# Decoder trunk with expert retrieval on one core: the next tile's work rows dealt over the gather groups by a load table instead of evenly

## The chip, the cores and the metric

The kernel runs on one core of a Trainium2 chip. The metric is device time in microseconds of one execution of the whole program. Differences of a few microseconds matter here, so times are given to a tenth.

## The reference, cut to what matters

Two layers, each a token mixer and then a retrieval over 16384 experts. The mixer joins an attention, a pooling and a state-space branch. The retrieval picks 128 experts (8 heads, 16 each) for every token and uses one row of `u_tab` and one of `v_tab` for each pick:

```python
for l in range(DEPTH):                       # 2 layers
    x = mixer_sublayer(x, ...)               # attention, pooling, S5 scan, output projection
    x = x + peer_ffn(rms_norm(x, g2), ...)   # routing, then:
# peer_ffn, per token, 8 heads x 16 picks:
u_sel = u_tab[ee]; v_sel = v_tab[ee]                       # 128 rows of 1024 floats each
act = gelu(einsum('td,tkd->tk', h, u_sel))
out = einsum('tk,tkd->td', gates * act, v_sel)
```

The sequence has 256 tokens, handled as two tiles of 128, so there are four steps: layer 0 tile 0, layer 0 tile 1, layer 1 tile 0, layer 1 tile 1 (steps 0 to 3 in the code, `n`).

## The kernel before

**Gathers.** Each step gathers 128 expert rows per token, one pick for all 128 tokens at a time: one indirect DMA from POOL's queue (L552) brings 128 rows of 8 KB (the u row and the v row side by side) into one of 13 buffers called `slot`. Four gathers make a group (`quad` in the code), and a step has 32 groups, numbered 0 to 31; "group 14 of step 0" holds gathers 14.0 to 14.3 here.

**What is done with a gather.** DVE multiplies the u half with the activations and sums it up (L1276, the "dots", one instruction a gather). When the four dots of a group are done, ACT applies gelu and gate and writes a small diagonal matrix for each gather (L866, L873, L882, together called "weigh"). PE then multiplies that diagonal with the v half and adds into PSUM (L1650, called "the additions" here; the trace counts 32 matmuls a group). Only then is the slot free: gather number E waits on POOL's queue for the additions of gather E-13. Gather 14.1 therefore waits for the first gather of group 11, and in general gather q.1 waits for the additions of group q-3.

**The other work.** While step n gathers, the kernel also computes what the next step needs: the mixer of the next tile and its routing (the top-16 searches that give the indices). This work is cut into stages with names, and tables of work rows (`MIX0`, `MIX`, `MIX1`, `ROUTES`) list stages that go together. The stages that matter below: `normA`, `normT` (RMS norm and its transposes), `u`, `p`, `f` (input projections, PE L1339, L1348, L1356), `bu`, `scan`, `backA`, `backB`, `y` (the state-space branch; `y` is 16 small matmuls, L1420 and L1421, that need what `backB` wrote), `qkv`, `att0` to `att4` with `max` and `nrm` (attention, two heads a row: logits on PE at L1462 to L1464, maximum on DVE at L1149, exponential on ACT at L776, normalisation on DVE at L1141 and L1142, transpose on PE at L1517, product with V at L1528), `mixp` (L1560), `merge`, `out0` to `out3`, `x1`, `h2T`, `route0` to `route7`, and `tab4` to `tab7`, which are tensor operations on POOL.

**The order.** `script()` (L112) writes one list, `ORDER`, and every engine walks through the same list and emits its own part of each entry; nothing is reordered later. For a group it writes `open`, then the work rows dealt to the group, then `close`. The engines use these marks differently:

- POOL issues the group's four gathers at `open`.
- DVE does the group's dots at `open`, so before the group's work rows.
- ACT does the group's weigh at `close`, so after its part of the work rows.
- PE does at `close` the additions of the group before (`add_last`), so after its part of this group's work rows.

So the additions of group 11 stand on PE behind the work row of group 12. Each engine is in order: what waits holds up all that is behind it.

**Other queues.** SP's queue loads weight chunks of 1.05 to 1.15 MB into a ring of two; a chunk is asked for when PE has used the chunk two before it. The loads and their order stay, and they move with the rows that use the chunks.

Of the kernel before, what the change touches and what calls it, by code (L numbers as in the profile page):

```python
# [42 lines left out]
QUADS = PICKS // GRP  # L43
# [65 lines left out]
ROUTES = tuple((f"route{h}",) for h in range(1, PH))  # L109


def script():  # L112

    order = [("mix", s, 0) if type(s) is str else ("mix",) + s for s in MIX0]
    for n in range(STEPS):
        if n == 0:  # L120

            rows = [(1, r) for r in ((), ("qkn",), ("qkT", "v"))]
            rows += [(0, r) for r in ROUTES[1:]] + [(1, r) for r in MIX1]
        else:
            rows = [(n + 1, r) for r in MIX + ROUTES] if n + 1 < STEPS else []
        at = 0
        for quad in range(QUADS):
            order.append(("open", n, quad))
            if quad == 0 and n:
                order.append(("mix", "drain", n - 1))  # L130
            done = at
            while at < len(rows) * (quad + 1) // QUADS:
                step, row = rows[at]
                order += [("mix", s, 2 if s[:3] == "tab" or s == "bT" else step) for s in row]
                at += 1
            order.append(("close", n, quad))
            for step, row in rows[done:at]:

                order += [("mix", "soft" + s[5:], step) for s in row if s[:5] == "route"]
    return order + [("open", n, QUADS), ("close", n, QUADS), ("mix", "drain", STEPS - 1)]  # L140


ORDER = script()


# [1641 lines left out]
```

How the kernel before makes its waits and increments, by code:

```python
        @block.sync  # L458
# [10 lines left out]
            sp.dma_start(tabp[:, :], tabs[0]).then_inc(S["tab_in"], 16)  # L469
            sp.dma_start(sml[:, SMALL_FIRST:], small[0, :, SMALL_FIRST:]).then_inc(S["rest_in0"], 16)
            for i in range(6):
                chunk(CH_Q + i)
            sp.dma_start(xs[:, 1, :], x[1]).then_inc(S["x_in1"], 16)
            for i in (2, 0, 1, 3):
                chunk(CH_OUT + i)
            for c, (n, i) in enumerate(RING):
                if n == 1 and RING[c - 1][0] == 0:
                    sp.wait_ge(S["bT_ready"], 1)
                    sp.dma_start(tabp[:, :], tabs[1]).then_inc(S["tab_in"], 16)
                if n == 2 and RING[c - 1][0] == 1:
                    sp.wait_ge(S["routed"], 2 * PH)
                    sp.dma_start(sml[:, 0:SMALL_FIRST], small[1, :, 0:SMALL_FIRST]).then_inc(S["small_in1"], 16)
                    sp.dma_start(sml[:, SMALL_FIRST:], small[1, :, SMALL_FIRST:]).then_inc(S["rest_in1"], 16)
                if c == 1:
                    sp.wait_ge(S["s_ready"], 1)
                    sp.wait_ge(S["chunk_used"], uses(0, CH_OUT + 2))
                if c >= 2:
                    sp.wait_ge(S["chunk_used"], uses(*RING[c - 2]))
# [3 lines left out]
                for half in range(2):  # L494
                    cols = slice(half * 512, half * 512 + 512)
                    sp.wait_ge(S["drained"], 2 * n + half + 1)
                    sp.dma_start(out[n - 2, :, cols], xs[:, n % 2, cols]).then_inc(S["out_written"], 16)
```

## Time and profile before

| | before |
|---|---|
| median of 3 runs | 1567.14 us (1565.43 to 1570.59) |
| the profiled execution | 1569.86 us, of which the span from first to last instruction is 1568.1 us |
| busy: PE, DVE, ACT, POOL | 68%, 69%, 35%, 40% of the span |
| moved by DMA | 623.52 MB, mean 398 GB/s |
| granted TensorE clock, mean | 0.822 of full speed |

No engine is busy for much more than two thirds of the span. The 16 DMA engines are: leaving out the beginning and the last few microseconds they move about 421 GB/s almost throughout.

### The profile page before, as it was taken

The numbers are of one execution on the slowest core, as the hardware profiler recorded it, in microseconds if no ns is written. First come the engines' busy times: TensorE is split into PE (matmuls) and PEld (weight loads), VectorE is DVE, ScalarE is ACT, GpSimd is POOL, SyncE is SP. The second block draws the span as 40 slices with busy tenths as digits, with TensorE's granted clock in tenths as the row PEclk, the third lists the DMA queues.
The fourth block names the chain that finished last, engine by engine and source line by source line (L and its number), as shares of the span: only waits on it lengthen the run. The fifth ranks groups of instructions, "written<-read, shape, count | busy, mean of one in ns | idle before, by whom it ended". The sixth has DMA issues, their size and how long they took to land. (4 is left out here: it accounts for less than half of the span.)

```text
span 1568.1 us, 19501 instructions
## 1 busy us (share of the span) xinstructions
PE 1068.1 (68%) x6868; PEld 552.9 (35%) x6868; DVE 1088.3 (69%) x2496; ACT 552.8 (35%) x1677; POOL 633.1 (40%) x580
## 2 busy tenths in 40 slices
PE   8899645884864776677686566698587555555664
PEld 6676411431642333332463143343164211111111
DVE  7766999554899786564689858466489965445545
ACT  4433442442333432352344431354234432222222
POOL 1025334442683543443343434434234344554441
PEclk9999877888888878788798788978788787777668
DMA  9259999899999999999999999999999999999996
GB/s 380 79 192 422 421 421 422 337 422 422 412 421 399 393 421 421 421 421 421 391 422 421 421 421 422 420 420 421 422 413 421 421 419 422 421 421 422 421 421 275
DMA packets 86210, 623.52 MB, mean 398 GB/s; under 512 B 9952, under 2 KB 9952, under 8 KB 11104
## 3 DMA queue, kind: packets, MB, share of 16 engines
q0 software_dynamic: 73728, 536.90, 82.7%
q1 hardware_dynamic: 12384, 85.37, 13.3%
q8 instruction: 54, 0.88, 0.2%
q14 instruction: 44, 0.36, 0.1%
HBM read 621.19 MB, written 1.05 MB: 397 GB/s over the span
## 5 line engine op out<-in xcount | busy, mean ns | idle before, releaser
L552 POOL DMA_INDIRECT slot<-experts,idx x512 | 594.8, 1162 | 888.7 <-PE psum L1650 696.0
L1276 DVE CUSTOM_DVE_ANT_0 slot<-slot,h 128x1024 f32<-128x1024 f32 x512 | 617.1, 1228 | 387.6 <-DMA slot<-experts,idx 356.7
L1650 PE MATMUL psum<-slot,diag 64*64 64x512 f32 x4080 | 593.8, 731 | 322.3 <-ACT diag L882 319.1
L1650 PEld LDWEIGHTS psum<-slot,diag 64*64 64x64 f32 x4080 | 173.7, 164 | 688.4 <-ACT diag L882 369.4
L866 ACT ACTIVATE ge<-ge 128x4 f32<-128x4 f32 x129 | 26.5, 206 | 483.4 <-DVE ge L1276 482.5
L1611 PE MATMUL psum<-hT,ring 128*128 128x128 f32 x1024 | 139.4, 302 | 29.8 <-DMA ring<-weights 24.2
L1611 PEld LDWEIGHTS psum<-hT,ring 128*128 128x128 f32 x1024 | 135.5, 217 | 32.8 <-issue 25.7
L882 ACT ACTIVATE diag<-cst,ge 128x64 f32<-128x64 f32 x510 | 136.3, 337 | 5.6 <-PE psum L1650 1.4
L866 ACT ACT_TABLE_LOAD x54 | 69.3, 1283 | 179.9 <-DVE ge L1276 176.3
L873 ACT ACTIVATE ge<-ge,gate 128x1 f32<-128x1 f32 x512 | 109.1, 283 | 4.2
L1584 PE MATMUL psum<-ring,work 128*128 128x512 f32 x96 | 51.0, 680 | 12.8 <-DVE work L1167 12.8
L1406 PE MATMUL psum<-ring,hT 128*128 128x256 f32 x192 | 48.1, 407 | 6.0 <-DVE work L916 6.0
L1406 PEld LDWEIGHTS psum<-ring,hT 128*128 128x128 f32 x192 | 38.1, 204 | 19.0 <-DVE work L916 8.0
L1276 DVE DVE_READ_ACCUMULATOR2_ANT ge<- 128x1 f32 x512 | 42.1, 82 | 0.0
L860 ACT ACT_TABLE_LOAD x30 | 38.5, 1283 | 0.5
L845 ACT COPY work<-psum 128x256 f32<-128x256 f32 x32 | 11.9, 373 | 70.4 <-PE psum L1611 68.7
L1584 PEld LDWEIGHTS psum<-ring,work 128*128 128x128 f32 x96 | 19.8, 217 | 44.1 <-issue 28.6
L1620 PE MATMUL psum<-ring,work 128*128 128x128 f32 x128 | 23.3, 306 | 12.8 <-ACT work L845 8.2
L1620 PEld LDWEIGHTS psum<-ring,work 128*128 128x128 f32 x128 | 17.1, 194 | 37.8 <-issue 29.0
L1595 PE MATMUL psum<-cst,h 128*128 128x128 f32 x32 | 7.0, 390 | 31.5 <-DVE h L1187 31.5
L1420 PE MATMUL psum<-work,sml 128*32 128x128 f32 x64 | 4.9, 386 | 31.8 <-DVE carry L1078 31.8
L1462 PE MATMUL psum<-kT,qT 64*128 64x256 f32 (+1 forms) x48 | 19.4, 493 | 8.1 <-DVE kT L1122 8.1
(270 smaller groups left out, 1093.2 us busy)
## 6 DMA issues: line engine op xcount, KB each, us to landing
ring<-weights SPq DMA_DIRECT2D x32, 1152.0 KB
ring<-weights SPq DMA_DIRECT2D x28, 1024.0 KB
slot<-weights SPq DMA_DIRECT2D x12, 1024.0 KB, 21.5
slot<-experts,idx POOLq DMA_INDIRECT x512
sml<-small SPq DMA_DIRECT2D x2, 1160.0 KB, 10.2
xs<-x SPq DMA_DIRECT2D x2, 512.0 KB, 14.7
out<-xs SPq DMA_DIRECT2D x4, 256.0 KB
cst<-consts SPq DMA_DIRECT2D x1, 564.5 KB, 5.9
```

Of the source, the lines that this page charges most:

```text
L552: pool.indirect_dma_start(out=slot[:, place(E), :], out_offset=None, in_=src, in_offset=bass.IndirectOffsetOnAxis(ap=idx[:, n % 2, e:e + 1 ...
L860: told(act.activation(bs[:, 1, :], bs[:, 0, :], ACT.Exp, bias=rs[:, 0:1], accum_out=rs[:, 1:2]), "gexp_ready")
L866: told(act.activation(ge[:, 1, G % 2, :], ge[:, 0, G % 2, :], ACT.Gelu_apprx_tanh), "gelu_ready")
L873: ins = act.activation(ge[:, 2, G % 2, i:i + 1], ge[:, 1, G % 2, i:i + 1], ACT.Copy, scale=gate[:, n % 2, e:e + 1])
L882: act.activation(diag[:, d % DIAGS, :], c_("fold"), ACT.Copy, scale=ge[:, 2, G % 2, i:i + 1]).then_inc(S["diag_ready"], 1)
L1276: ins = dve.tensor_tensor_reduce(u, u, h2[:, n % 2, :], 1.0, 0.0, ALU.mult, ALU.add, d[:, i:i + 1])
L1406: ins = pe.matmul(bank[:, (i % 2) * 256:(i % 2) * 256 + 256], hT_(n)[:, k, :], c[:, k, :], start=(k == 0), stop=(k == KD - 1))
L1462: pe.matmul(o, qT[rows, t, h // 2, :], kT[rows, h // 2, 0:w], start=True, stop=False)
L1584: ins = pe.matmul(out_at(n)[:, half, :], merged(n, k), c[:, (k % 2) * D + half * 512:(k % 2) * D + half * 512 + 512], start=(k == (4 if n ...
L1611: ins = pe.matmul(PB[:, 2 + h % 2, i * P:i * P + P], c[:, k, i * P:i * P + P], hT[:, k, :], start=(k == 0), stop=(k == KD - 1))
L1620: ins = pe.matmul(PB[:, 2 + h % 2, 256 + i * P:256 + i * P + P], qTs[:, h % 2, i * P:i * P + P], raw[:, KD * 256 + i * P:KD * 256 + i * P ...
L1650: ins = pe.matmul(acc[HALF * half:HALF * half + HALF, i, :], diag[rows, d % DIAGS, :], slot[rows, place(E), D + half * 512:D + half * 512 ...
```

## The change

The dealing rule in `script()` is replaced. Before, a group's share was a count of rows: after group q, `len(rows) * (q + 1) // 32` rows had been dealt. Now each row has a load, one plus a number for each of its stages from the table `LOAD`, and a row is dealt to group q when the dealt loads with it do not exceed (q + 1)/32 of the sum. The order of the rows stays; only the groups change, so what moves is each row's place among the dots, the weighs and the additions.

```diff
+LOAD = {"normA": 4, "normT": 4, "u": 4, "p": 4, "cum": 1, "bu": 6, "scan": 8, "backA": 4, "backB": 4, "y": 3, "z": 1,
+        "glu": 2, "qkn": 3, "qkT": 3, "qkv": 3, "att": 2, "max": 1, "nrm": 2, "sq": 1, "merge": 6, "out": 4, "x1": 4,
+        "h2T": 2, "rp": 4, "route": 9}
+def load(row):
+    return 1 + sum(LOAD.get(stage.rstrip("0123456789") if stage not in LOAD else stage, 0) for stage in row)
...
-        at = 0
+        at, total, dealt = 0, sum(load(row) for _, row in rows), 0
...
-            while at < len(rows) * (quad + 1) // QUADS:
+            while at < len(rows) and (dealt + load(rows[at][1])) * QUADS <= total * (quad + 1):
                 step, row = rows[at]
+                dealt += load(row)
```

Which rows land in which group, where it differs and matters below:

| group | step 0, before | step 0, now | steps 1 and 2, before | steps 1 and 2, now |
|---|---|---|---|---|
| 0 | (none) | qkn | drain | drain, normA |
| 1 | qkn | qkT v | normA | normT |
| 2 | qkT v | route2 | normT | u, p, f, cum, cm |
| 3 | route2 | route3 | u | bu |
| 4 | route3 | (none) | p, f, cum, cm | (none) |
| 5 to 11 | route4 ... backA | the same | bu ... qkv5 | one group or two earlier up to backB, then y at 9 as before |
| 12 | backB | backB, y, z | qkT v | att0 |
| 13 | y, z | glu, pool | att0 | att1, mixp and att2 |
| 14 | glu, pool | att0, att1, mixp | att1, mixp | att3 |
| 15 | att0, att1, mixp | att2 | att2 | att4, sq |
| 16 | att2 | att3 and att4, sq | att3 | merge |
| 19 | merge | out1 and out2 | out0 | out3, x1 |
| 22 to 29 | out2 ... route4 | empty at 22, 27 | out3, x1 ... route5 | empty at 21, 25, 28 |
| 30 | route5, tab7 | route6 | route6 | route6 |
| 31 | route6 and route7 | route7 | route7 | route7 |

PE in step 0, from the matmuls of `bu` (L1389 before, L1400 now) on. First before, then now; `slot,diag` are the additions, 16 a group in this listing, and `work,sml` and `work,ncim` are the first matmuls of `y`.

```order
L1389 MATMUL psum<-uT,bT 128x128 x16
L1650 MATMUL psum<-slot,diag 64x512 x64
L1420 MATMUL psum<-work,sml 32x128
L1421 MATMUL psum<-work,ncim 32x128
L1420 MATMUL psum<-work,sml 32x128
```

```order
L1400 MATMUL psum<-uT,bT 128x128 x16
L1661 MATMUL psum<-slot,diag 64x512 x48
L1431 MATMUL psum<-work,sml 32x128
L1432 MATMUL psum<-work,ncim 32x128
L1431 MATMUL psum<-work,sml 32x128
```

Four groups of additions (8 to 11) stood ahead of `y`; now three do, and the additions of group 11 stand behind it.

PE in step 2, from the rows of `att1` on, first before and then now: `cst,work` are the transposes (L1517, now L1528), `kT,qT`, `cT,cM` and `cst` the logits, `work,V` the product with V, `h,sml` is `mixp`.

```order
L1528 MATMUL psum<-work,V 64x128 x4
L1560 MATMUL psum<-h,sml 128x128 x2
L1650 MATMUL psum<-slot,diag 64x512 x16
L1517 MATMUL psum<-cst,work 128x128 x4
L1462 MATMUL psum<-kT,qT 128x256
```

```order
L1539 MATMUL psum<-work,V 64x128 x4
L1571 MATMUL psum<-h,sml 128x128 x2
L1528 MATMUL psum<-cst,work 128x128 x4
L1473 MATMUL psum<-kT,qT 128x256
L1474 MATMUL psum<-cT,cM 128x256
```

The additions that stood between `att1` and the transposes of `att2` are gone from there; they now follow `att2`'s last matmul.

PE at the opening of step 1, first before and then now: `ring,hT` with 8 matmuls is `p`, `hT,sml` is `f`, `uT,bT` is `bu`.

```order
L1348 MATMUL psum<-ring,hT 128x256 x8
L1356 MATMUL psum<-hT,sml 8x128 x8
L1650 MATMUL psum<-slot,diag 64x512 x16
L1389 MATMUL psum<-uT,bT 128x128 x16
L1650 MATMUL psum<-slot,diag 64x512 x16
```

```order
L1350 MATMUL psum<-hT,ring 128x128 x16
L1359 MATMUL psum<-ring,hT 128x256 x8
L1367 MATMUL psum<-hT,sml 8x128 x8
L1661 MATMUL psum<-slot,diag 64x512 x16
L1400 MATMUL psum<-uT,bT 128x128 x16
```

Before, `u` had additions between itself and `p`; now `u`, `p` and `f` run as one stretch ahead of one group's additions.

## Rows read from the trace of the kernel before

**Rows 1.** The page: busy DMA in 40 slices, and POOL's DMA queue

```profile
DMA  9259999899999999999999999999999999999996
...
q0 software_dynamic: 73728, 536.90, 82.7%
```

**Rows 2.** Stretches: length, busy time of engines, granted clock, DMA share, GB/s

```profile
290.00:310.00 20.00, 20.00 (x117) 10.51 (x116) 11.32 (x25) 11.31 (x31) 7.22 (x7) 0.78 0.68 256
485.00:535.00 50.00, 26.53 (x200) 11.92 (x204) 46.99 (x119) 20.09 (x59) 22.19 (x17) 0.78 0.95 381
765.00:785.00 20.00, 17.78 (x135) 12.41 (x134) 15.24 (x47) 7.51 (x26) 8.75 (x8) 0.88 0.93 362
...
295.00:296.00 1.00, 1.00 (x8) 0.67 (x5) 0.73 (x5) 0.89 (x3) 0.00 (x0) 0.50 0.26 107
```

**Rows 3.** Timeline of POOL, gathers 14.0, 15.1, 17.0, 17.1: start, length, idle before

```profile
247.06 1.21 POOL L552 DMA_INDIRECT slot<-experts,idx  x1 [0.30 <-issue]
...
270.32 1.28 POOL L552 DMA_INDIRECT slot<-experts,idx  x1 [6.35 <-PE psum L1650]
...
282.11 0.94 POOL L552 DMA_INDIRECT slot<-experts,idx  x1 [0.30 <-issue]
298.91 1.77 POOL L552 DMA_INDIRECT slot<-experts,idx  x1 [15.86 <-PE psum L1650]
```

**Rows 4.** Timeline of PE in step 0: additions of 11, `y`, additions of 12, of 14

```profile
254.90 5.07 PE L1650 MATMUL psum<-slot,diag 64*64 64x512 f32 x32 [9.71 <-ACT diag L882]
...
266.14 0.68 PE L1420 MATMUL psum<-work,sml 128*32 128x128 f32 x8 [6.17 <-DVE carry L1078]
...
268.03 5.33 PE L1650 MATMUL psum<-slot,diag 64*64 64x512 f32 x32
...
296.62 4.69 PE L1650 MATMUL psum<-slot,diag 64*64 64x512 f32 x32
```

**Rows 5.** Waits of DVE from 191 to 277: total, times, longest

```profile
DVE slot L1276 <- DMA slot<-experts,idx: 0.5, 1, 0.5
```

**Rows 6.** Timeline of DVE: last dots of groups 6 and 15, end of `backB`

```profile
190.03 1.23 DVE L1276 CUSTOM_DVE_ANT_0 slot<-slot,h 128x1024 f32<-128x1024 f32 x1 [0.46 <-DMA slot<-experts,idx]
...
265.91 0.17 DVE L1078 COPY carry<-work 128x8 f32<-128x8 f32 x1
...
284.74 1.23 DVE L1276 CUSTOM_DVE_ANT_0 slot<-slot,h 128x1024 f32<-128x1024 f32 x1 [1.26 <-DMA slot<-experts,idx]
```

**Rows 7.** Timeline of step 2: last dots of groups 13, 14, additions behind `att1`, `att2`

```profile
1027.74 1.23 DVE L1276 CUSTOM_DVE_ANT_0 slot<-slot,h 128x1024 f32<-128x1024 f32 x1 [1.23 <-DMA slot<-experts,idx]
...
1036.70 3.66 PE L1650 MATMUL psum<-slot,diag 64*64 64x512 f32 x32
...
1037.67 1.23 DVE L1276 CUSTOM_DVE_ANT_0 slot<-slot,h 128x1024 f32<-128x1024 f32 x1 [1.25 <-DMA slot<-experts,idx]
1038.09 1.61 POOL L552 DMA_INDIRECT slot<-experts,idx  x1 [0.87 <-PE psum L1650]
...
1049.52 5.41 PE L1650 MATMUL psum<-slot,diag 64*64 64x512 f32 x32
```

**Rows 8.** Timeline of step 1: last dot of group 14, additions behind `att2`

```profile
662.69 1.23 DVE L1276 CUSTOM_DVE_ANT_0 slot<-slot,h 128x1024 f32<-128x1024 f32 x1 [1.26 <-DMA slot<-experts,idx]
...
672.08 4.70 PE L1650 MATMUL psum<-slot,diag 64*64 64x512 f32 x32
```

**Rows 9.** Timeline of step 0: last dot of group 17, additions behind `att4`

```profile
311.73 1.28 DVE L1276 CUSTOM_DVE_ANT_0 slot<-slot,h 128x1024 f32<-128x1024 f32 x1 [1.08 <-DMA slot<-experts,idx]
...
321.26 6.01 PE L1650 MATMUL psum<-slot,diag 64*64 64x512 f32 x32
```

**Rows 10.** Timeline at step openings: additions of group 0, then `u` and `p`

```profile
516.62 5.62 PE L1650 MATMUL psum<-slot,diag 64*64 64x512 f32 x32 [17.63 <-ACT diag L882]
...
900.36 6.67 PE L1339 MATMUL psum<-hT,ring 128*128 128x128 f32 x32 [3.72 <-DVE hT L916]
...
910.55 3.72 PE L1348 MATMUL psum<-ring,hT 128*128 128x256 f32 x16
```

**Rows 11.** Timeline of DVE: the write of the indices while `tab7` runs on POOL

```profile
454.64 6.61 DVE L1245 SCALAR_TENSOR_TENSOR idx<-ex 128x16 uint32<-128x16 f32 x1
```

## The prediction

> **What bounds the kernel now.** I read the slices of the page first. DMA stands at 9 in nearly every slice once the gathers have begun, and POOL's queue alone moves 536.90 MB in 512 gathers [rows 1]. That is 1.049 MB a gather, or 2.49 us at the 421 GB/s of a full stretch. The number of bytes is fixed, and after the start nothing but DMA is full for long. So the time after the start is bytes over rate plus the time in which DMA has nothing to do, and the change can act only on the latter; I call such a time a dry spell.
>
> The view by stretches then finds the dry spells. A full stretch has a share of 1.01. From 290 to 310 it is 0.68, so 0.33 x 20 = 6.6 us are missing; from 485 to 535 0.06 x 50 = 3.0 us; from 765 to 785 0.08 x 20 = 1.6 us [rows 2]. About 0.4 us more is scattered. All together 11.6 us: no dealing of rows can win more.
>
> Then the timeline says what a dry spell comes from. POOL issued gather 17.0 at 282.11 and 17.1 only at 298.91, after 15.86 us idle, released by the additions [rows 3]. Those additions (group 14) began at 296.62 [rows 4], behind the row with att0 and att1 in group 15, which needs DVE work after that group's dots. The last of these dots began at 284.74, having waited for its landing, and ended at 285.97 [rows 6]. So the chain took 10.65 us from the end of the dots to the additions and 2.29 to the issue. The spell began at about 295, where the share has fallen to 0.26 [rows 2]; 6.6 us later, at 301.6, DMA was back, 2.7 after the issue. The last gather of group 15 lies five gathers ahead of 17.0, so it landed at 295 - 12.45 = 282.55, and DVE was through with it 3.4 us later.
>
> This gives a budget. From the end of a group's dots, if DVE keeps up with the landings, DMA has 12.45 - 3.4 = 9.05 us until it is dry. The additions behind that group's rows, the issue and the restart must fit in. A row whose PE work hangs on DVE work of the same group needs 10.65 + 2.29 + 2.7 = 15.65 us, and 15.65 - 9.05 is the 6.6 again. A row whose PE work hangs only on earlier groups has a group more, 9.96 us.
>
> **The change, part by part.** No instruction is added or removed, and the bytes are the same; SP's loads and POOL's tables move with their rows. What counts is where two rows now share a group, so that PE waits for DVE's part of the first ahead of its additions.
>
> *backB and y in group 12 of step 0.* y needs what backB writes at 265.91, and its matmuls begin at 266.14; the additions of group 11 began at 254.90, well ahead of that [rows 4, 6]. Now they stand behind y and begin where group 12's additions began before, at 268.03 [rows 4]. Queued behind them is gather 14.1, which then goes out at 270.32 as 15.1 did [rows 3], and DMA restarts at 273.0. The queue then holds nothing after 14.0, issued at 247.06 [rows 3]. It landed twelve gathers (29.9 us) ahead of the dry point at 295, at 265.1. That is a spell of 7.9 us. It presumes that DVE reaches backB no earlier than before. qkn, qkT, route2 and route3 do move one group forward, but the last dot of group 6 waited 0.46 us for its landing [rows 6], which takes away any lead won earlier, and after it DVE waits no more until 277 [rows 5]. I keep 6 to 9.
>
> *att0 and att1, group 14 of step 0.* With 14.1 restarted at 273.0 the last gather of group 14 lands at 280.5, and DVE again keeps up with the landings; so the same budget holds, 6.6 at the clock of 1.2 GHz that was granted there. At 2.4 GHz the chain from dots to additions is 1036.70 - 1028.97 = 7.7 and the issue 1.4 [rows 7], in all 11.8, so 2.8 dry. I take the middle, 4.7.
>
> *att3 and att4, group 16 of step 0.* From dots (313.01) to att4's additions (321.26) it is 8.25 [rows 9], so 13.25 at most, or 4.2 dry. About half was ACT doing another group's weigh first, which now comes after: 2.1, bounds 0 and 4.2.
>
> *att1 and att2, group 13 of steps 1 and 2.* They shared no group before. In step 2 the chain is 7.7 at 2.4 GHz and 1049.52 - 1038.90 = 10.6 at 1.2 [rows 7], the same spell as in step 0: 4.7, bounds 2.8 and 6.6. In step 1 the tile has half the keys, and 672.08 - 663.92 = 8.2 [rows 8] gives 13.2, so 4.1 at most; I take 2.5, from 0.
>
> *Openings.* The 3.0 us at 485 to 535 came with two routes ahead of the first dots of step 1. One route now stands a group earlier, and group 27 is empty, so DVE comes earlier against the landings. Against that, normA in group 0 puts ACT's norm ahead of its weigh, so the additions that began at 516.62 come later, and u and p (6.67 and 3.72) and f run in one stretch ahead of one group's additions [rows 10]. I take 1.5 for both openings, bounds 0 and 6: nothing if the lead covers it; the long stretch less the lead of one empty group otherwise.
>
> *The rest.* x1, h2T and rp follow each other as before, so the 1.6 at 765 and the scattered 0.4 stay: 2.0, bounds 1 and 3. out1 and out2 in one group need no DVE work of their own group, and the empty groups have no cost. Step 3 has no rows.
>
> Sum after: 7.9 + 4.7 + 2.1 + 2.5 + 4.7 + 1.5 + 2.0 = 25.4 us against 11.6, so 13.8 more. The profiled execution took 1569.9, 2.7 above the median of the runs; so 1583.7 for it, and 1581 as a median.
>
> At DVE's port the traces give one price: the write of the indices took 6.61 us, from 454.64 to the end of tab7's work on POOL [rows 11]. It is not in the sum, since tab7 meets one route's row now as before. The Trainium skill ("SBUF — State Buffer", Who interferes with whom) says that a DVE instruction with two SBUF inputs contends with a GpSimd instruction that reads SBUF, and that the one that comes second waits for the whole of the other. By that rule the cost depends on which DVE instruction tab5 to tab7 meet at their new places; the row agrees, and the case is the third rival.
>
> **The rivals.**
> - *Dry spells come from DVE's backlog, and an even load removes them.* DVE was without a wait from 191 to 277 [rows 5], just ahead of the largest spell. If that decides, all spells but the 2.0 go: 1569.9 - 9.6 = 1560.3, or 1557.5 as a median. Against it: the last dot of group 15 waited 1.26 us for its landing [rows 6], so there was no backlog when the spell's chain began. It decides the case if chains behind caught-up dots leave DMA fed. The Trainium skill ("Perfetto Trace Analysis", Optimization Strategy) advises to interleave regimes with different most-contended engines, which is what an even load does; by that advice the time falls as in this rival, and no run here shows it yet.
> - *The lead won early is kept.* If DVE carries 8 us from groups 1 to 4 to backB, the first term falls away: 13.8 - 7.9 = 5.9, so 1573. The 0.46 us wait in group 6 speaks against it.
> - *The opening of step 1 gets worse.* If tab6 and tab7 hold DVE for another 6.61 us [rows 11] and the long stretch finds no lead, the openings cost 6 and not 1.5: 1585.5, or more with the slow clock in all the att rows, up to 1593.
> - *No change.* The first term absent and every att chain at 2.4 GHz: 13.8 - 7.9 - 1.9 - 2.1 - 1.9 = 0, so 1567.
>
> **How the numbers follow.** My forecast 0.55 (1573 to 1592), backlog 0.08, lead kept 0.15, opening 0.15, no change 0.07. The likeliest gives 1581. The low bounds of all terms sum to 14.6 (3 us more than now, 1570), the high bounds to 39.4 (27.8 more, 1595). The range 1570 to 1594 leaves out the backlog case, no change and some of the edge. A measurement here tells a change of 0.3%, 4.7 us, from none. Slower: my forecast, the opening and nearly all of lead kept, 0.83; within 0.3%: no change and the rest of lead kept, 0.09; faster: 0.08.
>
> **What would show it.** In the trace after, POOL idles about 20 us before 14.1 in step 0, the stretch 260 to 275 has a DMA share far under 1.01 and the additions of group 11 start behind y. Steps 1 and 2 each show a new spell near group 15 and the one before step 1 shrinks. I am wrong if DMA stays full through group 14 of step 0, or if gather 15.1 in step 2 goes out less than 6 us after the dots of group 13 (9.05 less the restart).

## The result and the profile after

| | before | after |
|---|---|---|
| median | 1567.56 us (1565.43 to 1570.59, 4 runs) | 1584.37 us (1582.40 to 1586.68, 4 runs) |
| the profiled execution | 1569.86 us, span 1568.1 | 1584.8 us, span 1583.0 |
| granted TensorE clock, mean | 0.822 | 0.823 |

The changed kernel takes 1.0109 times as long, with a 95% interval of 1.0097 to 1.0121: 16.8 us more by the medians, 14.9 by the spans. I had predicted 1581.

The page after still has DMA at 9 nearly everywhere. Behind the start the 8s are the slices to look into. A slice is 39.6 us, so they lie at 237 to 317 (two), 633 to 673 and 1029 to 1069; before had one, at 274 to 314 [rows 1].

```profile
DMA  9159998899999999899999999989999999999997
```

The stretches of the changed kernel; columns as in [rows 2] (length, busy time of PE, PE's weight loads, DVE, ACT and POOL, granted clock, DMA share, GB/s). The first three lines are the stretches that [rows 2] shows for before.

```profile
290.00:310.00 20.00, 20.00 (x120) 10.25 (x118) 11.96 (x26) 11.94 (x33) 8.81 (x7) 0.83 0.65 251
485.00:535.00 50.00, 27.16 (x176) 13.53 (x168) 44.41 (x118) 19.21 (x52) 17.57 (x16) 0.80 1.01 417
765.00:785.00 20.00, 14.19 (x112) 10.87 (x116) 17.66 (x63) 8.15 (x25) 6.76 (x7) 0.91 1.02 423
260.00:275.00 15.00, 9.33 (x100) 4.96 (x104) 11.65 (x21) 3.16 (x12) 4.23 (x4) 0.68 0.46 173
320.00:330.00 10.00, 8.76 (x73) 3.96 (x66) 4.74 (x7) 8.15 (x22) 6.56 (x8) 0.96 0.91 319
665.00:675.00 10.00, 10.00 (x52) 4.69 (x53) 6.16 (x14) 4.96 (x16) 3.88 (x2) 0.63 0.50 181
1040.00:1055.00 15.00, 13.75 (x63) 6.81 (x63) 7.59 (x18) 7.13 (x22) 3.43 (x2) 0.62 0.48 183
```

What is missing to a share of 1.01, times the length, is the dry time, as in the prediction (a share is rounded to 0.01, so 0.1 us in 20; it is a mean over 16 DMA engines, so a dry time can also mean that some of them stood still while others went on). The sum goes from 11.6 to 29.5 us:

| place | before | predicted after (bounds) | measured after |
|---|---|---|---|
| backB and y, group 12 of step 0 (260 to 275) | 0 | 7.9 (6 to 9) | 8.2 |
| att0 and att1, step 0 (290 to 310) | 6.6 | 4.7 (2.8 to 6.6) | 7.2 |
| att3 and att4, step 0 (320 to 330) | 0 | 2.1 (0 to 4.2) | 1.0 |
| att1 and att2, step 1 (665 to 675) | 0 | 2.5 (0 to 4.1) | 5.1 |
| att1 and att2, step 2 (1040 to 1055) | 0 | 4.7 (2.8 to 6.6) | 8.0 |
| openings (485 to 535) | 3.0 | 1.5 (0 to 6) | 0 |
| the rest (765 to 785, scattered) | 2.0 | 2.0 (1 to 3) | 0 |
| sum | 11.6 | 25.4 | 29.5 |

That is 17.9 more dry time for a span that is 14.9 longer. The gap lies at the two ends. The first gather goes out 1.0 us earlier (101.92 against 102.89 on POOL's timeline), and in the last 28 us of the span DMA is busier: the stretches 1540 to 1568 of before and 1555 to 1583 of after have shares of 0.53 and 0.59, another 1.7 us. 17.9 - 1.0 - 1.7 = 15.2.

Now the places. First POOL, gathers 14.0, 14.1, 16.0 and 16.1 of step 0 (start, length, idle before and its releaser), which answer to [rows 3]:

```profile
247.54 1.08 POOL L563 DMA_INDIRECT slot<-experts,idx  x1 [0.81 <-issue]
269.85 1.77 POOL L563 DMA_INDIRECT slot<-experts,idx  x1 [21.23 <-PE psum L1661]
...
281.56 0.94 POOL L563 DMA_INDIRECT slot<-experts,idx  x1 [0.30 <-issue]
297.42 1.76 POOL L563 DMA_INDIRECT slot<-experts,idx  x1 [14.93 <-PE psum L1661]
```

POOL idles 21.23 us before 14.1, released by the additions. PE in the same time (`y`, the additions of group 11, the transposes of att0 inside the shared group, the additions of group 13), which answer to [rows 4]:

```profile
265.67 0.68 PE L1431 MATMUL psum<-work,sml 128*32 128x128 f32 x8 [19.19 <-DVE carry L1089]
267.56 4.69 PE L1661 MATMUL psum<-slot,diag 64*64 64x512 f32 x32
286.34 1.20 PE L1528 MATMUL psum<-cst,work 128*128 128x128 f32 x4 [5.66 <-DVE work L1153]
295.13 4.56 PE L1661 MATMUL psum<-slot,diag 64*64 64x512 f32 x32
```

PE stood still for 19.19 us, waiting for the carry of backB, with the additions of group 11 ready behind `y`. Before, they began at 254.90 [rows 4]. And DVE, which ends backB at 265.62 and the dots of group 14 at 284.48 (answers to [rows 6]):

```profile
265.45 0.17 DVE L1089 COPY carry<-work 128x8 f32<-128x8 f32 x1
283.25 1.23 DVE L1287 CUSTOM_DVE_ANT_0 slot<-slot,h 128x1024 f32<-128x1024 f32 x1 [2.80 <-DMA slot<-experts,idx]
```

The chain of att0 and att1 is 295.13 - 284.48 = 10.65 us, then 297.42 - 295.13 = 2.29 to the issue: both the same as before to the hundredth, one group earlier.

The spell of step 2, from the end of the dots of group 13 (a timeline of all engines; ACT's row is the load of the table for the exponential):

```profile
1036.92 1.23 DVE L1287 CUSTOM_DVE_ANT_0 slot<-slot,h 128x1024 f32<-128x1024 f32 x1 [1.25 <-DMA slot<-experts,idx]
1038.68 1.28 ACT L787 ACT_TABLE_LOAD   x1 [4.24 <-DVE att_s L1160]
1041.25 1.28 PE L1528 MATMUL psum<-cst,work 128*128 128x128 f32 x4 [5.46 <-DVE work L1153]
1042.47 1.22 PE L1473 MATMUL psum<-kT,qT 64*128 64x256 f32 x2
1048.98 4.80 PE L1661 MATMUL psum<-slot,diag 64*64 64x512 f32 x32
1051.27 1.77 POOL L563 DMA_INDIRECT slot<-experts,idx  x1 [17.28 <-PE psum L1661]
```

PE is done with att1 and idles 5.46 us until DVE has att1's normalisation, which DVE does behind its dots. Then PE runs at 1.2 GHz: the granted clock is 0.50 from 1042.5 to 1049, and a pair of logit matmuls takes 1.22 us. The additions begin 1048.98 - 1038.15 = 10.8 us after the dots. Step 1 has the same picture, with 6.82 us of idle time, a granted clock of 0.50 from 664 to 668, additions 668.37 - 660.28 = 8.1 us after the dots, and the issue again 2.29 later, at 670.66:

```profile
663.08 0.99 PE L1528 MATMUL psum<-cst,work 128*128 128x128 f32 x2 [6.82 <-DVE work L1153]
668.37 5.66 PE L1661 MATMUL psum<-slot,diag 64*64 64x512 f32 x32
```

### The profile page after: what moved, and what is told of

Read it like the earlier page. It is cut to its first block and busy times, and to the rows that moved or that the text cites. A ratio compares the mean times of both kernels' runs of the same rounds, so it can differ in the third digit from the quotient of the medians.

```text
span 1583.0 us, 19498 instructions
## 1 busy us (share of the span) xinstructions
PE 1062.3 (67%) x6868; PEld 551.5 (35%) x6868; DVE 1086.6 (69%) x2496; ACT 547.0 (35%) x1672; POOL 634.7 (40%) x580
## 3 DMA queue, kind: packets, MB, share of 16 engines
q1 hardware_dynamic: 12384, 85.37, 13.1%
## 5 line engine op out<-in xcount | busy, mean ns | idle before, releaser
L1622 PE MATMUL psum<-hT,ring 128*128 128x128 f32 x1024 | 140.2, 303 | 26.5 <-DMA ring<-weights 17.2
L623 ACT ACTIVATE work<-xs 128x1024 f32<-128x1024 f32 x6 | 6.3, 1056 | 63.5 <-DVE xs L927 63.5
L1631 PEld LDWEIGHTS psum<-ring,work 128*128 128x128 f32 x128 | 16.7, 190 | 30.5 <-issue 22.2
L1631 PE MATMUL psum<-ring,work 128*128 128x128 f32 x128 | 22.8, 300 | 4.9 <-ACT work L856 4.4
```

The costliest lines, as they stand in the source:

```text
L1622: ins = pe.matmul(PB[:, 2 + h % 2, i * P:i * P + P], c[:, k, i * P:i * P + P], hT[:, k, :], start=(k == 0), stop=(k == KD - 1))
L1631: ins = pe.matmul(PB[:, 2 + h % 2, 256 + i * P:256 + i * P + P], qTs[:, h % 2, i * P:i * P + P], raw[:, KD * 256 + i * P:KD * 256 + i * P ...
```

## The experiments

The theory: a dry spell arises where rows that hang on each other share a group. The rivals: DVE's load makes it, wherever the rows stand; or any sharing does; and for its size: TensorE's clock, or the length of DVE's and ACT's work. In several kernels a table `PUT` names the group of a row (key: the step that the row computes for, and its first stage), and the rest is dealt as in the kernel that it starts from. Some expectations take a dry time from the bytes of 5 us stretches instead of the share, which gives more: 7.9, 4.8, 2.8 and 3.9 us where the shares give 6.6, 3.0, 1.6 and 2.7.

**split: before, with att0 and att1 apart.** Nothing else moves except that all rows ahead of them stand one group earlier.

```diff
-            rows = [(1, r) for r in ((), ("qkn",), ("qkT", "v"))]
+            rows = [(1, r) for r in (("qkn",), ("qkT", "v"))]
```

> The kernel before with one edit: the empty row at the head of step 0's list is taken out, so every row up to att0 stands one group earlier, and att0 and att1 no longer share group 15. Theory (a dry spell comes from rows that share a group and whose PE work hangs on DVE work of that group): the 6.6 us between 290 and 310 go, nothing else moves; 1567.6 - 6.6 = 1561, and POOL's issue of gather 17.1 is no longer late. Rival (the spell is DVE's backlog from backB to glu, which reaches DVE without a wait from 191 to 277): the same rows load DVE as before, so at least half of the spell stays; 1564 to 1568. Rival (any earlier dealing wins or loses by the opening): the double route in group 31 is untouched, so the 3.0 us at 485 to 535 stay by both theories.

Measured: 1562.44 us (1560.27 to 1564.18), ratio to before 0.9965 (0.9953 to 0.9977). Its stretches:

```profile
280.00:310.00 30.00, 28.60 (x166) 14.65 (x164) 18.50 (x41) 17.43 (x44) 10.36 (x10) 0.77 1.01 421
470.00:525.00 55.00, 26.41 (x196) 12.13 (x199) 52.93 (x147) 24.62 (x69) 20.88 (x17) 0.78 0.96 387
```

The spell is gone, with DVE loaded as before; the opening keeps 0.05 x 55 = 2.8 us. The spell was the sharing.

**y_early: after, with backB and y apart.**

```diff
+PUT = {(0, f"route{h}"): h for h in range(4, PH)}
+PUT.update({(1, r): 8 + i for i, r in enumerate(("bu", "scan", "backA", "backB", "y"))})
```

> The changed kernel with step 0's rows from route4 to y dealt one group earlier, so that the empty group 4 is used, backB stands alone in group 11 and y alone in group 12; all else as changed. Theory: the spell between 260 and 275 (8.3 us in 5 us windows) goes, the one of att0 and att1 at 290 to 305 stays within 1 us of 7.2; 1584.4 - 8.3 = 1576. Rival (DVE's backlog of backA, backB and y makes the spell, wherever y stands): a spell of 4 us or more stays between 235 and 285; 1580 to 1584.

Measured: 1579.58 us (1577.22 to 1580.46), ratio 1.0074 (1.0061 to 1.0087). Two of its stretches:

```profile
240.00:275.00 35.00, 20.58 (x164) 9.21 (x164) 29.82 (x47) 11.19 (x41) 15.46 (x12) 0.79 1.01 421
655.00:675.00 20.00, 18.94 (x114) 9.01 (x117) 11.95 (x28) 12.20 (x37) 10.09 (x7) 0.78 0.70 270
```

The spell of y is gone as the theory says. Of its 8.2 us 4.8 come back by the medians and 7.6 by the two profiled runs, the only ones whose spells are known. The other spells moved a little both ways: att0 and att1 in step 0 lose 6.2 us, not 7.2, att1 and att2 in step 1 0.31 x 20 = 6.2, not 5.1.

**att_apart: after, with the attention rows apart.**

```diff
+PUT = {(1, r): 15 + i for i, r in enumerate(("att1", "att2", "att3", "att4", "merge", "out0", "out1"))}
+PUT.update({(1, "out2"): 21})
+PUT.update({(1, r): 22 + i for i, r in enumerate(("out3", "h2T", "route0", "route1", "route2", "route3"))})
+PUT.update({(n, r): 14 + i for n in (2, 3) for i, r in enumerate(("att2", "att3", "att4", "merge", "out0"))})
+PUT.update({(n, r): g for n in (2, 3) for r, g in (("out1", 18), ("out2", 19), ("out3", 20), ("h2T", 21))})
```

> The changed kernel with the attention rows in groups of their own: in step 0 att0 to att4 in groups 14 to 18, in steps 1 and 2 att2 to att4 in groups 14 to 16, and what follows one or two groups later, into groups that were empty. backB and y still share group 12 of step 0. Theory: the spells 7.2 (step 0, group 14), 0.95 (group 16), 5.1 (step 1) and 8.0 (step 2) go, 21 us; up to 2.0 come back behind x1, h2T and rp, which lose the empty group behind them; 1584.4 - 21.3 + 1 = 1564 (1563 to 1566). Rival (the spells are the load of attention on DVE and ACT, and not its place): the same work follows in the same order, half of it stays; 1572 or more. Rival (the lead of the empty groups was what removed the loss at the openings): 3 us come back there, 1567.

Measured: 1570.42 us (1568.03 to 1572.65), ratio 1.0014 (1.0005 to 1.0023).

```profile
280.00:330.00 50.00, 45.26 (x278) 23.02 (x281) 31.12 (x63) 29.59 (x82) 23.99 (x23) 0.83 1.01 419
490.00:530.00 40.00, 20.91 (x140) 11.48 (x132) 34.84 (x83) 13.91 (x38) 12.06 (x11) 0.79 0.96 371
1125.00:1140.00 15.00, 12.65 (x110) 7.28 (x108) 11.95 (x41) 7.51 (x26) 8.78 (x8) 1.00 0.84 326
```

From 280 to 330 nothing is lost any more; nor is it at the two places of steps 1 and 2 (1.01 both). That is 21.3 us. But 0.05 x 40 = 2.0 us are back at the opening of step 1 and 0.17 x 15 = 2.6 behind x1 in step 2, where the shift has filled the empty groups. So the empty groups of the changed dealing had been worth something. They explain 4.6 us of what is missing: 14.0 us came back where about 20 were expected, and 21.3 - 4.6 would be 16.7; the other 2.7 are not traced.

**pair_att and pair_out: before, with one pair of rows in a group.** The first puts together rows that hang on each other, the second rows that don't; in both the group behind is empty.

```diff
+PUT = {(2, "att2"): 14, (3, "att2"): 14}
```

> The kernel before with one row moved in steps 1 and 2: att2 is dealt into group 14 with att1, and group 15 stays empty. Theory (PE work that hangs on DVE work of the same group makes the spell): a new spell of about 5 us in step 1 and 8 us in step 2, as in the changed kernel, where the same two rows shared group 13; 1568 + 13 = 1581. Rival (a spell is made by load that piles up on DVE): two groups still carry the same two rows, and DVE waits for landings here, so at most 2 us; 1568 to 1570.

```diff
+PUT = {(1, "out2"): 21, (2, "out2"): 20, (3, "out2"): 20}
```

> The kernel before with one row moved in each of steps 0 to 2: out2 is dealt into out1's group, and the group behind stays empty. Their PE work needs no DVE work of their own group. Theory: no spell there; 1568, within 2 us. Rival (any two rows in one group hold up the additions, and more work of PE in one stretch does so the most): a spell at three places, 3 to 8 us each; 1577 or more.

Measured: pair_att 1576.96 us (1575.40 to 1578.10), ratio 1.0053 (1.0039 to 1.0066), where 1581 was expected; pair_out 1568.04 us, ratio 0.9998 (0.9989 to 1.0007). The new spells of pair_att are 0.27 x 15 = 4.1 and 0.41 x 15 = 6.2 us:

```profile
665.00:680.00 15.00, 15.00 (x100) 7.13 (x103) 8.65 (x19) 7.08 (x25) 7.87 (x6) 0.78 0.74 291
1045.00:1060.00 15.00, 15.00 (x94) 7.35 (x94) 9.02 (x18) 7.40 (x25) 6.78 (x5) 0.82 0.60 230
```

and pair_out has none (this stretch holds its pairs of step 1):

```profile
650.00:760.00 110.00, 75.70 (x436) 30.93 (x428) 59.56 (x113) 43.10 (x128) 43.73 (x40) 0.83 1.01 421
```

In both kernels two neighbouring groups carry the same two rows as before, and only their sharing is new. So sharing alone costs nothing. The two pairs also differ in the work that they give DVE, but split shows that the same rows on DVE make no spell when they stand apart, and in the changed kernel's spell of step 2 DVE is busy for only 7.59 of 15 us. What costs is the dependence.

**fill and fill_all: after, with PE kept at work during its wait.** Both repeat the two matmuls of mixp, which stand just ahead of the wait, in steps 1 and 2: nine times and fourteen times.

```diff
-                for pr in range(2):
+                for pr in (0, 1) * (9 if n > 1 else 1):
```

> The changed kernel with the two matmuls of mixp done nine times over instead of once in steps 1 and 2 (same operands and result, the repeats are extra work): about 8 x 0.71 = 5.7 us of work for PE at the place where it idled 5.46 us (step 2) and 6.82 us (step 1) between att1 and the transposes of att2. Theory (the attention terms were larger than predicted because PE, idle while it waits for DVE and ACT of the same group, comes back at 1.2 GHz): with PE busy the granted clock after the wait is that of 2.4 GHz; in step 2 the work from the transposes to the additions then takes about 4.4 us as in att1's own row, not 7.73, and the issue 1.3, not 2.29, so its spell falls from 8.0 to about 4; in step 1 from 5.1 to about 3; 1584.4 - 6 = 1578. The added work makes the kernel faster. Rival (the chain's length is DVE's and ACT's, or the clock falls all the same): 1584, or some us above it through the added work.

> As the run named fill, with mixp's two matmuls done fourteen times instead of nine: 14 x 0.477 = 6.7 us, so that PE has no idle time at all ahead of att2's transposes in step 2 and next to none in step 1. Theory (the clock falls through PE's idle time): the granted clock stays at 2.4 GHz through att2's logits, which then take 0.70 us each and not 1.22; the spell of step 2 falls from 8.5 to about 5.5 (the filler ends 0.7 us late), that of step 1 stays; 1582. Rival (the clock falls there for another reason than idle time ahead): the logits take 1.22 us again, and the longer filler adds about a microsecond; 1585 to 1587.

Measured: fill 1584.87 us (1584.39 to 1585.39), no change against 1584.37; fill_all 1579.17 us (1576.75 to 1581.72), ratio to before 1.0062 (1.0047 to 1.0077) against 1.0109. I had mis-sized a repeat: nine took 4.29 us, 0.477 each, not 0.71. So in fill PE still idled for 1.66 us, and then ran at 1.2 GHz (PE's rows of step 2: transposes, logits):

```profile
1040.72 0.44 PE L1528 MATMUL psum<-cst,work 128*128 128x128 f32 x2 [1.66 <-DVE work L1153]
1041.74 1.22 PE L1473 MATMUL psum<-kT,qT 64*128 64x256 f32 x2
```

In fill_all it had no idle time, and the logits take 0.70 (filler, transposes, logits, additions, and the stretch):

```profile
1035.93 6.52 PE L1571 MATMUL psum<-h,sml 128*128 128x128 f32 x56
1042.28 0.60 PE L1528 MATMUL psum<-cst,work 128*128 128x128 f32 x4
1042.81 0.70 PE L1473 MATMUL psum<-kT,qT 64*128 64x256 f32 x2
...
1046.36 3.66 PE L1661 MATMUL psum<-slot,diag 64*64 64x512 f32 x32
```

```profile
1040.00:1060.00 20.00, 19.18 (x146) 11.28 (x145) 13.00 (x30) 14.00 (x40) 9.76 (x7) 1.00 0.79 310
```

The granted clock is 1.00 there, and the dry time 0.22 x 20 = 4.4 us, against 8.0 in the changed kernel. More work made the kernel faster: by 5.2 us by the medians, with all its runs under all those of the changed kernel, and by 3.1 by the profiled runs. Not all that differs is the filler's doing. At att0 and att1 of step 0, ahead of any filler, the stretch 285 to 305 loses 0.23 x 20 = 4.6 us in fill and 4.4 in fill_all, against 7.2 in the changed kernel, in the same order and with the logits at the same granted clock of 0.50: one spell can differ by 2 to 3 us between executions. In step 1 the longer filler ended 1.12 us ahead of DVE, the clock fell, and its spell stayed, as expected.

**rule: after, with every row apart from the row that it hangs on.** The groups for it come from the output rows, which pair_out had shown to share without cost.

```diff
+PUT = {(0, f"route{h}"): h for h in range(4, PH)}
+PUT.update({(1, r): 8 + i for i, r in enumerate(("bu", "scan", "backA", "backB", "y", "glu", "att0", "att1", "att2", "att3", "att4", "merge"))})
+PUT.update({(n, r): 14 + i for n in (2, 3) for i, r in enumerate(("att2", "att3", "att4", "merge"))})
+PUT.update({(n, f"out{i}"): (20 if n == 1 else 18) + i // 2 for n in (1, 2, 3) for i in range(4)})
+PUT.update({(n, "h2T"): 22 if n == 1 else 20 for n in (1, 2, 3)})
```

> The changed kernel with one rule added to its dealing: a row whose PE work hangs on DVE work never shares a group with the row that it hangs on. Step 0: route4 to att4 in groups 4 to 18, one row each, merge in 19. Steps 1 and 2: att1 to att4 in groups 13 to 16, merge in 17. The groups for it come from out0 with out1 and out2 with out3, x1, which now share. The empty groups behind h2T and among the routes stay in steps 1 and 2; in step 0 the one among the routes. Theory: all the spells of the attention rows and of y go, and with the empty groups those at the openings and behind x1 stay away: no spell above 2 us; the changed kernel less about 30 us of spells, 1584.4 - 30 = 1554 (1551 to 1558), faster than both. Rival (out2, out3 and x1 in one group make a spell of their own, since x1's DVE work ends later against the landings): 2 to 5 us in each of three steps; 1560 to 1569. Rival (only DVE's backlog matters, which this does not change against the changed kernel): 1580 or more.

Measured: 1561.18 us (1560.54 to 1561.98), ratio to before 0.9952 (0.9939 to 0.9965). It beats both kernels, but by 7 us less than the expectation, and it can't be told from split with its one row (0.9965, 0.9953 to 0.9977).

```profile
255.00:335.00 80.00, 68.60 (x434) 33.15 (x435) 56.00 (x106) 40.48 (x115) 36.66 (x32) 0.80 1.01 421
480.00:525.00 45.00, 27.45 (x200) 14.91 (x200) 33.66 (x81) 17.10 (x45) 14.14 (x12) 0.73 1.01 411
...
880.00:895.00 15.00, 15.00 (x97) 10.00 (x96) 10.62 (x19) 3.97 (x17) 5.22 (x4) 0.83 0.83 313
...
1250.00:1265.00 15.00, 12.59 (x88) 4.23 (x92) 11.67 (x21) 5.80 (x25) 9.16 (x8) 0.77 0.95 366
```

All the old spells are gone, the opening of step 1 is full, and new losses of 0.18 x 15 = 2.7 and 0.06 x 15 = 0.9 us stand at the openings of steps 2 and 3. The first lies before gather 3.1 of step 2. In the changed kernel and in rule, in that order, POOL waited equally long for it:

```profile
901.64 1.32 POOL L563 DMA_INDIRECT slot<-experts,idx  x1 [11.28 <-PE psum L1661]
```

```profile
883.69 1.27 POOL L570 DMA_INDIRECT slot<-experts,idx  x1 [11.33 <-PE psum L1668]
```

The changed kernel lost nothing there. What differs is how far apart the sixteen parts of one gather land. Each part marks its landing in the trace (some marks are missing), and the dot waits for the last: where DVE stands ready, as for gather 14.1 of step 0 in the changed kernel, the dot begins 0.02 us after it. Gather 3.0, the last one queued ahead of 3.1, landed from 905.36 to 909.28 in the changed kernel and from 881.92 to 890.81 in rule. So in rule its first part was through 1.8 us before the issue of 3.1 began, and a part of DMA stood still while another had work left: the share is 0.47 from 882 to 886. Gather 3.1 then landed from 888.95 to 893.61: the distance had fallen from 8.9 to 4.7 us. DVE was not later here: the first gather of step 2 lay 7.6 us in its buffer between its last landing and its dot in the changed kernel, 7.9 in rule and 8.2 in rule_up (the 13 and 14.6 us of DVE's lag in the expectations below come out larger, since they are not counted from the last landing).

So the parts of the gathers drift apart while DMA is full, and a dry spell brings them together: in the changed kernel they lie 4.8 us apart at gather 15.0 of step 2, ahead of its spell, and 0.6 at 15.1. Time in which the early parts stand still is therefore not lost in full, and spells don't add up quite.

**rule_up, one_each and rule_late: three variations.** rule_up sets u and p apart at the openings; one_each is the dealing of before with one row in each group and routes without a gap; rule_late moves rule's empty groups between and behind the routes.

```diff
+PUT.update({(n, r): g for n in (2, 3) for r, g in (("p", 3), ("bu", 4))})
```

> The run named rule with u and p apart at the openings of steps 1 and 2: u in group 2, p with f in group 3, bu in group 4 (which was empty). In that run the largest spell left was 3.9 us at 880 to 895, where the additions stand on PE behind u, p and f in one stretch (886.75 to 895.82). Theory (what stands on PE between the wait for DVE's norm and the additions makes this spell): it goes, the 0.9 us at 510 to 520 with it, nothing else moves; 1561.2 - 4.5 = 1557, a kernel faster than both. Rival (the lag of DVE behind the landings, 13 us there, makes it): DVE's rows stay as they were up to bu, which comes a group later and closes the empty group in which DVE caught up; the spell stays or moves a group on; 1560 to 1563.

```diff
-            rows = [(1, r) for r in ((), ("qkn",), ("qkT", "v"))]
+            rows = [(1, r) for r in (("qkn",), ("qkT", "v"))]
...
-        ("out0",), ("out1",), ("out2",), ("out3", "x1"), ("h2T", "rp"), ("route0",), ("route1",),
+        ("out0",), ("out1", "out2"), ("out3", "x1"), ("h2T", "rp"), ("route0",), ("route1",),
...
-       ("out1",), ("out2",), ("out3", "x1"), ("h2T", "rp"), ("route0",))
+       ("out1",), ("out2",), ("out3", "x1"), ("h2T", "rp"), (), ("route0",))
```

> The dealing of before by count, with three edits of the tables: the empty row at the head of step 0's list is out, out1 and out2 of step 0 are one row, and an empty row stands behind h2T and rp in steps 1 and 2. So every group has one row, no row shares a group with one that it hangs on, and the routes follow each other without an empty group. Theory (two causes: rows that hang on each other in one group, and routes without a gap behind which DVE falls back): the 7.9 us at 290 to 310 and the 2.8 us behind x1 go, the 4.8 us at the opening of step 1 stay, since the routes of step 0 still fill groups 24 to 31 (one route less in group 31 changes little); 1568.3 - 11 = 1557 to 1560. Rival (the double route of group 31 made the loss at the opening): it goes too; 1553 to 1556.

```diff
+PUT.update({(n, r): 4 + i for n in (2, 3) for i, r in enumerate(("qkv0", "qkv1", "qkv2", "y", "glu", "qkT", "att0", "att1", "att2", "att3", "att4", "merge"))})
+PUT.update({(n, r): g for n in (2, 3) for r, g in (("qkv5", 8), ("out0", 16), ("out1", 16), ("out2", 17), ("out3", 17), ("h2T", 18))})
+PUT.update({(n, f"route{h}"): 20 + 3 * (h // 2) + h % 2 for n in (2, 3) for h in range(PH)})
```

> The run named rule with the empty groups of steps 1 and 2 put later: none at 4 and 8 any more, so scan to merge stand at 4 to 15 and the routes begin at 20, two and then an empty group (22, 25, 28 and 31). The rows, their order and who shares a group with whom stay. Theory (the spells that are left at the openings of steps 2 and 3 come from DVE, which is 14.6 and 18.9 us behind the landings there after a row of routes): with empty groups between and behind the routes DVE comes to the opening less behind, the spells of 3.9 at 880 to 895 and 2.0 at 1250 to 1265 go, the others stay; 1561.2 - 6 = 1555. Rival (u, p and f in one stretch make the first of them, whatever DVE's lag): it stays; 1559 to 1561. Rival (without the empty groups 4 and 8 the state-space rows fall behind): a new spell of 2 us or more between 540 and 640; 1558 or more.

Measured: rule_up 1561.14 us (1559.82 to 1561.80), ratio 0.9958 (0.9944 to 0.9972); one_each 1562.18 us (1561.12 to 1564.13), ratio 0.9966 (0.9952 to 0.9979); rule_late 1561.13 us (1560.89 to 1562.74), ratio 0.9958 (0.9944 to 0.9971). In rule_up the spell stays, 0.20 x 15 = 3.0 us, so the stretch of u, p and f was not its cause:

```profile
880.00:895.00 15.00, 14.90 (x104) 7.92 (x104) 13.56 (x24) 6.85 (x28) 7.07 (x6) 0.79 0.81 315
```

one_each missed its 1557 to 1560. Its opening of step 1 loses 0.09 x 45 = 4.1 us with a single route in group 31, so it was not the double route either, and x1 in step 2 loses 0.20 x 10 = 2.0, although an empty group stands behind h2T, so I can't say what the loss behind x1 hangs on:

```profile
480.00:525.00 45.00, 26.79 (x164) 11.41 (x168) 40.66 (x102) 19.70 (x59) 17.74 (x13) 0.67 0.92 350
1130.00:1140.00 10.00, 10.00 (x95) 5.87 (x88) 4.97 (x8) 4.23 (x18) 7.69 (x7) 1.00 0.81 310
```

In rule_late the first opening loses half of what it did in rule (0.09 x 15 = 1.4), the second nothing:

```profile
880.00:895.00 15.00, 15.00 (x103) 9.67 (x106) 9.38 (x17) 2.98 (x13) 4.17 (x4) 0.87 0.92 362
1250.00:1265.00 15.00, 8.04 (x52) 2.49 (x52) 7.99 (x15) 4.24 (x18) 7.78 (x8) 0.81 1.02 423
```

That fits DVE's lag as a part of their cause: the first gather of step 2 lay 2.4 us in its buffer, not 7.9, and 3.1 went out at 882.28, not at 883.69. But the whole time did not fall, so the expectation of 1555 missed. The end of the trace shows where those 2 us went (rule, then rule_late):

```profile
1540.00:1545.00 5.00, 2.11 (x12) 0.80 (x16) 2.47 (x4) 2.12 (x9) 0.00 (x0) 0.54 0.77 320
```

```profile
1540.00:1545.00 5.00, 2.45 (x12) 0.80 (x16) 2.54 (x5) 2.12 (x9) 0.00 (x0) 0.76 0.34 144
```

The transfers of rule_late thin out earlier, but from 1545 to 1549 the share is 0.06 in both, one sixteenth: one transfer at a time is still going on, and the last ends at 1549.5 in rule and at 1549.1 in rule_late. The span ends 9.9 to 10.0 us behind that point in every kernel here. The parts of the last gather land 5.5 us apart in the changed kernel, 7.1 in rule and 9.6 in rule_late. What rule_late won in dry time stands there, in the distance between the parts; why one part falls behind the others, no run shows.

## Why the prediction was right, and where it missed

The direction, the mechanism and the places of the new spells were right. The sizes were less so: four of the seven terms lie outside their bounds. Three attention terms were too small, and att3 with att4, the openings and the rest too large, and that this cancelled in part (25.4 against 29.5 us of dry time) is luck. The bounds were also added up wrong: the low ones sum to 12.6 and not to 14.6 (1 us more than before, 1568), the high ones to 39.5.

*backB and y:* 7.9 predicted, 8.2 measured. POOL's idle time (21.23 us), the share of 0.46 and the additions behind y are as it said. y_early shows the cause. The rival that the lead of groups 1 to 4 is kept fell: backB ended at 265.62, within half a microsecond of before [rows 6].

*att0 and att1:* 4.7 predicted, 7.2 measured. The step that failed is "I take the middle" between the two clocks. The chain repeated at 1.2 GHz, 10.65 and 2.29 us, and the spell came out 0.6 above the upper bound, in the profiled run. In fill, with the same order and again 10.65 us, it is 4.6, so the clock does not set the size alone.

*att1 and att2:* 2.5 and 4.7 predicted, 5.1 and 8.0 measured, for the same reason. The wait for DVE in the same group, by which the rows become a problem, is also what leaves PE idle for 5.5 to 6.8 us, and in all three cases PE came back at 1.2 GHz. So clock and wait were no independent unknowns with a middle in these three. fill_all shows it: without the idle time the last dots end at 1038.67 and the chain is 1046.36 - 1038.67 = 7.7 us, that of my lower bound, and the spell falls by 3.6. Even the upper bounds (4.1 and 6.6) were exceeded by 1.0 and 1.4. The chains of 13.1 and 15.8 us (8.1 or 10.8, with 2.29 and 2.7) less the budget of 9.05 would be 4.0 and 6.8, so the budget was 1.1 or 1.2 us too long there. It rests on a misread row: the prediction lets the last gather of group 15 land at 282.55, but the dot that waited for it began at 284.74 [rows 6]. DVE was through 1.2 us after the last landing, not 3.4; the other 2.2 belong to the distance between the parts of a gather, which is no constant. It was 2.9 us at gather 17.0 of before, and 3.8 and 4.8 ahead of these two spells, which fits a shorter budget but does not prove it.

*att3 and att4:* 2.1 predicted, 1.0 measured; within its bounds.

*Openings and the rest:* 1.5 and 2.0 predicted, none measured. Here the rival that an even load feeds DMA was right in part. I had left the empty groups out of the sum ("the empty groups have no cost") and they were a gain: att_apart fills groups 22 and 27 and 2.0 us are back at the opening; one_each has no gap among the routes and loses 4.1. DVE's lag goes with it: the first gather of step 1 lay 26.4 us between its last landing and its dot in before, 17.2 in the changed kernel, 21.1 in att_apart and 22.8 in one_each. The Trainium skill ("Perfetto Trace Analysis", Optimization Strategy) says that interleaving regimes may help where the most-contended engine changes over time: at the openings these runs agree, about 3 us, and in the rows that share a group the dependence outweighs it, with 8.2 + 0.6 + 1.0 + 5.1 + 8.0 = 22.9 us more than before.

*The third rival*, tab6 and tab7 with the long stretch of u and p at the opening, did not come: the stretch 485 to 535 is full. DVE's write in [rows 11] did not wait for one instruction of POOL: it began 0.07 us ahead of tab7's tensor operations and lasted to the end of the last of them, from 454.71 to 461.21, so "the row agrees" holds for the wait and not for its length.

*The time itself:* 1569.9 + 13.8 less 2.7 gave 1581; with the measured terms and the two ends it is 1569.9 + 15.2 = 1585.1, and the profiled run took 1584.8.

## What to carry to other kernels

When work is dealt over time slots between which buffers are recycled, look first at who waits for whom inside a slot, and only then at its load: two attention rows that hang on each other cost 4 to 8 us here, two output rows that don't cost nothing. Where an engine is made to wait, count its slower return into the chain. And look at the parts of a transfer before a dry time is counted as lost: in rule 29.5 us of spells went and 3.6 came, but its span is 23.6 us shorter, not 25.9, and the parts of its last gather land 7.1 us apart instead of 5.5.

## What the runs showed of the hardware

The extra matmuls are the surprise. 6.5 us of useless work on PE ahead of a wait kept the granted clock at 2.4 GHz through it, took 3.6 us from the spell behind it and made the kernel 5.2 us shorter by the medians. 4.3 us of it, with 1.66 us of idle time left, did nothing: the transposes behind the wait still ran fast, and 1.0 us after PE had resumed the logits took 1.22 us. In step 1 of fill_all idle times of 1.12 and 0.19 us stood ahead of the same fall.

The sixteen parts of a gather do not stay together. Where DMA was full they drifted apart, in rule_late from 5.8 us (median of the gathers from 1100 to 1200) to 9.7 (from 1500 on), and behind a dry spell they were close again, 0.6 us at gather 15.1 of step 2 in the changed kernel. The kernel waits for the last part.
